# Experts in table order: dense dots against the whole first table, a grid of picks, and the second table by row

### What is the reference?

```python
D_MODEL, SEQ, PEER_HEADS, PEER_NKEYS, PEER_TOPK, PEER_BLOCK = 1024, 1024, 8, 128, 16, 128   # 16384 experts
def peer(h, w_query, sub_keys, u_tab, v_tab):
    hb_all = h.reshape(-1, PEER_BLOCK, D)
    def one_block(hb):
        q = (hb @ w_query).reshape(PEER_BLOCK, PEER_HEADS, 2, PEER_QDIM // 2)
        s = jnp.einsum('thpd,hpnd->thpn', q, sub_keys).astype(jnp.float32)
        s_half, i_half = lax.top_k(s, PEER_TOPK)
        cand = s_half[..., 0, :, None] + s_half[..., 1, None, :]
        cand_s, cand_i = lax.top_k(cand.reshape(PEER_BLOCK, PEER_HEADS, PEER_TOPK * PEER_TOPK), PEER_TOPK)
        i1 = jnp.take_along_axis(i_half[..., 0, :], cand_i // PEER_TOPK, axis=-1)
        i2 = jnp.take_along_axis(i_half[..., 1, :], cand_i % PEER_TOPK, axis=-1)
        expert = i1 * PEER_NKEYS + i2
        gate = jax.nn.softmax(cand_s, axis=-1)
        act = jax.nn.gelu(jnp.einsum('tpkd,td->tpk', u_tab[expert], hb).astype(jnp.float32),
                          approximate=False) * gate
        return jnp.einsum('tpk,tpkd->td', act.astype(v_tab.dtype), v_tab[expert])
```

### What does the change do?

The first table is laid out transposed in 32 blocks of 4 x 128 experts and is loaded whole; TensorE multiplies every expert's row with all 128 tokens (`dots_pe`), ScalarE applies the GELU. VectorE turns each token's picks into two one-hot matrices of 128 x 128, one scaled by the gate, and a product of them gives the token's grid of gates over the 128 x 128 experts (`grid_pe`); grid times activated dots is the weight of each expert for each token. A row of the second table is gathered only for an expert whose weights over the 128 tokens are not all zero (an index out of bounds is skipped), 128 experts by one gather, and the output is the sum of 128 products of a 128 x 128 weight tile with gathered rows (`values_pe`). The stages ahead of the experts keep their code, apart from semaphores that are shared. The diff, cut to its core:

```diff
-HEAD_J = PEER_TOPK
+LATER = 3840
 NJ = PEER_HEADS * PEER_TOPK
+N_EXPERTS = NKEYS * NKEYS
+UB = 4
+BLOCKS = NKEYS // UB
...
+        XA = Region(RT).take(NKEYS // 2, P)
+        XB = Region(RW).take(NKEYS // 2, P)
+        BLOCK_W = UB * D
+        late_rows = own_rows[:, D:4 * D]
+        D_BUFS = 3 * D // (UB * P)
+        early = [late_rows[:, i * UB * P:(i + 1) * UB * P] for i in range(D_BUFS)]
+        y_sum = rows[:, ROW_G1, :]
+        HALF_B = BLOCKS // 2
+        def x_block(b):
+            x = XA if b < HALF_B else XB
+            return x[:, UB * (b % HALF_B):UB * (b % HALF_B + 1), :].rearrange("p c t -> p (c t)")
...
+        u_places = [Region(at).take(BLOCK_W) for at in
+                    (RT, RT + BLOCK_W, RH + 2 * D, RX, RX + H4 * (HIST + S), RT + 2 * BLOCK_W)]
+        assert RT + 3 * BLOCK_W <= RK
+        (U_XA0, U_XA1, U_S0, U_S1, U_S2, U_S3) = range(6)
+        U_FIRST = [U_XA0, U_S0, U_XA1, U_S3, U_S1, U_S2]
+        U_RING = [U_S0, U_S3, U_S1, U_S2]
+        u_place = U_FIRST + [U_RING[i % 4] for i in range(BLOCKS - len(U_FIRST))]
...
+        VSLOTS = 16
+        v_slots = [u_places[V_ORDER[i // 4]][:, (i % 4) * D:(i % 4 + 1) * D] for i in range(VSLOTS)]
...
+        GROUPS = P // 4
+        U_BY_GROUP = {5 * i + 4: HALF_B + i for i in range(D_BUFS)}
+        U_LATE = HALF_B + D_BUFS
+        EXP_AT = HALF_B - 3
...
+        def load_u(sp, b):
+            k = u_place[b]
+            if u_before[b] is not None:
+                sp.wait_ge(u_mm, u_before[b] + 1)
+            sp.dma_start(u_places[k], ut[b]).then_inc(u_in[k], 16)
...
         def gather_pool(pool):
-            for j in range(NJ):
-                if j % HEAD_J == 0:
-                    pool.wait_ge(idx_done, j // HEAD_J + 1)
-                if j == FREE_SLOTS:
-
-                    pool.wait_ge(*released[seg0["query"] + 1])
-                if j == EARLY_SLOTS:
-
-                    pool.wait_ge(*released[seg0["query"] + 3])
-                if j >= RING:
-
-                    pool.wait_ge(y_mm, j - RING + 1)
-                row = bass.IndirectOffsetOnAxis(ap=idx[:, j:j + 1], axis=0)
-                if j < NJ - SPLIT:
-                    pool.indirect_dma_start(out=ring[j % RING], out_offset=None, in_=uv_tab[:, :], in_offset=row
-                                            ).then_inc(row_in[j % RING], 16)
-                else:
-                    row = bass.IndirectOffsetOnAxis(ap=half_idx[:, 0, j - NJ + SPLIT:j - NJ + SPLIT + 1], axis=0)
-                    pool.indirect_dma_start(out=ring[j % RING][:, 0:D], out_offset=None, in_=half_rows, in_offset=row
-                                            ).then_inc(row_in[j % RING], 16)
-            for n in range(SPLIT):
-                row = bass.IndirectOffsetOnAxis(ap=half_idx[:, 1, n:n + 1], axis=0)
-                pool.indirect_dma_start(out=ring[(NJ - SPLIT + n) % RING][:, D:2 * D], out_offset=None, in_=half_rows,
-                                        in_offset=row).then_inc(late_v[n], 16)
-
-        def finish_pool(pool):
+            for c in range(NKEYS):
+                if c % (NKEYS // 2) == 0:
+                    pool.wait_ge(idx_done, c // (NKEYS // 2) + 1)
+                if c < VSLOTS:
+                    if c % 4 == 0:
+                        pool.wait_ge(u_mm, BLOCKS - 4 + c // 4 + 1)
+                elif c % 2 == 0:
+                    pool.wait_ge(v_mm, c - VSLOTS + 2)
+                row = bass.IndirectOffsetOnAxis(ap=idx[:, c:c + 1], axis=0)
+                pool.indirect_dma_start(out=v_slots[c % VSLOTS], out_offset=None, in_=v_rows[:, :], in_offset=row,
+                                        bounds_check=N_EXPERTS - 1, oob_is_err=False).then_inc(v_in[c % VSLOTS // 2], 16)
...
+        def query_pe(pe, h):
+            w = weights(pe, seg0["query"] + h // 2)
+            if h >= 2:
+                pe.wait_ge(q_out, h - 1)
+            for x in range(2):
...
+        def dots_pe(pe, b):
+            pe.wait_ge(u_in[u_place[b]], u_from[u_place[b]] + 16 * u_use[b])
+            if b >= 2:
+                pe.wait_ge(u_out, b - 1)
+            w = u_places[u_place[b]].rearrange("p (c k n) -> p c k n", c=UB, k=KC)
+            for c in range(UB):
+                for kc in range(KC):
+                    ins = pe.matmul(u_bank(b)[:, c * P:(c + 1) * P], w[:, c, kc, :], h2T[:, kc, :], start=(kc == 0),
+                                    stop=(kc == KC - 1))
+            ins.then_inc(u_mm, 1)
+        def grid_pe(pe, g):
+            pe.wait_ge(oh_done, g + 1)
+            if g >= 4:
+                pe.wait_ge(gb_done, g - 3)
+            elif g == 0:
+                pe.wait_ge(sel_out, 1)
+            for i in range(4):
+                ins = pe.matmul(g_bank(g)[:, i * P:(i + 1) * P], oh1[g % 2][:, i, :], oh2[g % 2][:, i, :], start=True,
+                                stop=True)
+            ins.then_inc(g_mm, 1)
+        def values_pe(pe, c):
+            if c == 0:
+                pe.wait_ge(ga_done, GROUPS)
+                pe.wait_ge(row_done, N_ROWS + 2)
+            elif c >= NKEYS // 2 and c % UB == 0:
+                pe.wait_ge(x_mul, c // UB - HALF_B + 1)
+            if c % 2 == 0:
+                pe.wait_ge(v_in[c % VSLOTS // 2], 32 * (c // VSLOTS + 1))
+            for hf in range(2):
+                ins = pe.matmul(bank(hf), x_tile(c), v_slots[c % VSLOTS][:, hf * HALF:(hf + 1) * HALF], start=(c == 0),
+                                stop=(c == NKEYS - 1))
+                if c == NKEYS - 1 and hf == 0:
+                    ins.then_inc(v_mm, 1)
+            ins.then_inc(v_mm, 1)
+        def experts_pe(pe):
+            query_pe(pe, 0)
+            for h in range(PEER_HEADS):
+                if h + 1 < PEER_HEADS:
+                    query_pe(pe, h + 1)
+                scores_pe(pe, h)
+                dots_pe(pe, h)
+            for b in range(PEER_HEADS, HALF_B):
+                dots_pe(pe, b)
+            pe.wait_ge(sel_done, 1)
+            pe.wait_ge(q_out, PEER_HEADS)
+            for i in range(3):
+                ins = pe.transpose(bank(4)[:, i * P:(i + 1) * P], sel[:, i, :], ident[:, :])
+            ins.then_inc(sel_mm, 1)
+            for g in range(GROUPS):
+                grid_pe(pe, g)
+                if g in U_BY_GROUP:
+                    dots_pe(pe, U_BY_GROUP[g])
+            for b in range(U_LATE, BLOCKS):
+                dots_pe(pe, b)
+            for c in range(NKEYS):
+                values_pe(pe, c)
...
+            def dots_out(b):
+                act.wait_ge(u_mm, b + 1)
+                if b < HALF_B:
+                    to = x_block(b)
+                else:
+                    to = early[(b - HALF_B) % D_BUFS]
+                    if b >= U_LATE:
+                        act.wait_ge(x_mul, b - U_LATE + 1)
+                act.activation(to, u_bank(b), ACT.Gelu).then_inc(u_out, 1)
+            def grid_out(g):
+                act.wait_ge(ga_done, g + 1)
+                act.activation(XB[:, :, 4 * g:4 * g + 4], g_bank(g).rearrange("p (t c) -> p c t", t=4)[:, NKEYS // 2:, :],
+                               ACT.Copy).then_inc(gb_done, 1)
+            query_out(0)
+            for h in range(PEER_HEADS):
+                if h + 1 < PEER_HEADS:
+                    query_out(h + 1)
+                scores_out(h)
+                dots_out(h)
+            for b in range(PEER_HEADS, HALF_B):
+                if b == EXP_AT:
+                    act.wait_ge(c_dif, PEER_HEADS)
+                    act.activation(ce[:, :], ce[:, :], ACT.Exp).then_inc(c_exp, 1)
+                dots_out(b)
+            act.wait_ge(sel_mm, 1)
+            act.activation(selT[:, :, :], bank(4)[:, 0:3 * P].rearrange("p (i n) -> p i n", i=3), ACT.Copy
+                           ).then_inc(sel_out, 1)
+            for g in range(GROUPS):
+                grid_out(g)
+                if g in U_BY_GROUP:
+                    dots_out(U_BY_GROUP[g])
+            for b in range(U_LATE, BLOCKS):
+                dots_out(b)
 
...
-                step(dve.tensor_reduce(picked[:, :, :], eq, AX.X, ALU.add))
+                step(dve.tensor_reduce(sel[:, 0:2, o], eq, AX.X, ALU.add))
...
-                    dve.tensor_tensor_reduce(out=junk[j % 2], in0=uv[:, 0:D], in1=h2, scale=1.0, scalar=0.0,
-                                             op0=ALU.mult, op1=ALU.add, accum_out=dots[:, j:j + 1]
-                                             ).then_inc(dot_done, 1)
...
+            for h in range(PEER_HEADS):
+                search(h)
+            by_head = ce[:, :].rearrange("p (h k) -> p h k", h=PEER_HEADS)
+            dve.wait_ge(c_exp, 1)
+            step(dve.tensor_reduce(gs[:, :], by_head, AX.X, ALU.add))
+            step(dve.reciprocal(gs[:, :], gs[:, :]))
+            dve.tensor_tensor(sel[:, 2, :].rearrange("p (h k) -> p h k", h=PEER_HEADS), by_head,
+                              gs[:, :].unsqueeze(2).broadcast_to([P, PEER_HEADS, PEER_TOPK]), ALU.mult
+                              ).then_inc(sel_done, 1)
```

(183 more changed lines are left out.)

114 lines of the change are left out of this document (16 added, 98 removed).

### What does the profiler show before the change?

One profiled execution on the slowest core, in us unless ns is written; L12 is line 12 of the kernel. 1 busy time (PEld: TensorE's weight loads), 2 busy tenths in 40 slices (PEclk: granted clock), 3 DMA queues, 4 the chain that ended last, 5 costly groups with the idle time before them and its releaser, 6 DMA issues.

```text
span 927.7 us, 9296 instructions; the slowest of 8 cores (916.2 to 927.7 us)
## 1 busy us (share of the span) xinstructions
PE 730.4 (79%) x3114; PEld 461.8 (50%) x3114; DVE 518.0 (56%) x1186; ACT 328.5 (35%) x740; POOL 260.5 (28%) x278
## 2 busy tenths in 40 slices
PE   2589999589788999999999878577575758387576
PEld 1486645245458999897767823222222223132222
DVE  0654589678346666644426386564747474654434
ACT  3423788166763544314423213121211212031111
POOL 5002011101053746520000444334342315242320
PEclk9699999879887999969999978978787969898998
DMA  7985444733050000002035899999999999999994
GB/s 233 334 258 183 158 136 153 245 101 114 0 181 1 24 2 2 1 1 86 7 136 183 285 329 336 337 335 334 336 339 318 336 336 336 331 342 339 329 332 189
DMA packets 41057, 193.81 MB, mean 209 GB/s; under 512 B 5105, under 2 KB 5361, under 8 KB 23601
## 3 DMA queue, kind: packets, MB, share of 16 engines
q0 software_dynamic: 23408, 151.27, 48.5%
q1 hardware_dynamic: 17602, 41.94, 14.0%
HBM read 192.67 MB, written 0.52 MB: 208 GB/s over the span
## 4 chain that ended last, share of the span: by engine, by line
PE 43%; DMA 28%; DVE 18%; ACT 6%; issue 4%; POOL 0%; SPq 0%; POOLq 0%; DVEq 0%; ACTq 0%
DMA arena<-uv_tab,idx 23%; PE pair L1728 10%; PE pair L1248 5%; PE pair L1227 5%; PE pair L1967 4%; DVE own_rows L660 3%; PE pair L1682 3%; PE pair L548 3%; DVE arena L712 3%; DMA arena<-w_rows 3%; DMA arena<-x 2%; PE pair L1550 2%; PE pair L1503 1%; PE pair L1468 1%; PE pair L1279 1%
## 5 line engine op out<-in xcount | busy, mean ns | idle before, releaser
L1728 PE MATMUL pair<-arena,diag 128*128 128x512 f32 x512 | 266.1, 677 | 125.1 <-ACT diag L1758 125.1
L1728 PEld LDWEIGHTS pair<-arena,diag 128*128 128x128 f32 x512 | 107.2, 217 | 283.4 <-ACT diag L1758 163.7
L1837 DVE CUSTOM_DVE_ANT_0 arena<-arena 128x1024 f32<-128x1024 f32 x128 | 155.8, 1224 | 161.1 <-DMA arena<-uv_tab,idx 161.0
L1652 POOL DMA_INDIRECT arena<-uv_tab,idx x126 | 139.0, 1103 | 334.9 <-PE pair L1728 219.3
L1967 PE MATMUL pair<-arena 128*128 128x512 f32 (+1 forms) x368 | 142.8, 547 | 0.0
L1758 ACT ACTIVATE diag<-ident,act 128x128 f32<-128x128 f32 x128 | 45.4, 395 | 200.8 <-DVE act L1824 192.6
L1967 PEld LDWEIGHTS pair<-arena 128*128 128x128 f32 x368 | 65.5, 194 | 70.4 <-issue 70.4
L1165 POOL TENSOR_TENSOR arena<-arena,level 128x512 f32<-128x512 f32 x56 | 71.4, 1297 | 100.7 <-PE pair L1227 55.9
L660 DVE SCALAR_TENSOR_TENSOR own_rows<-arena,c_sb,own_rows 128x256 f32<-128x256 f32 x128 | 62.0, 485 | 12.5 <-DMA arena<-w_rows 8.4
L1227 PE MATMUL pair<-arena 128*128 128x64 f32 x384 | 53.2, 295 | 7.4 <-DVE arena L999 3.7
L1227 PEld LDWEIGHTS pair<-arena 128*128 128x128 f32 x384 | 51.7, 214 | 9.1 <-DVE arena L999 4.5
(11 more groups left out here) (299 smaller groups left out, 901.8 us busy)
## 6 DMA issues: line engine op xcount, KB each, us to landing
arena<-w_rows POOLq DMA_DIRECT2D x32, 512.0 KB, 4.7
arena<-w_in SPq DMA_DIRECT2D x6, 2048.0 KB, 12.5
arena<-w_mod SPq DMA_DIRECT2D x8, 1024.0 KB, 32.6
arena<-w_query SPq DMA_DIRECT2D x4, 2048.0 KB, 8.8
arena<-x SPq DMA_DIRECT2D x2, 2048.0 KB, 16.2
arena<-w_out SPq DMA_DIRECT2D x2, 2048.0 KB, 8.2
arena<-uv_tab,idx POOLq DMA_INDIRECT x126, 26.1
own_rows<-w_first SPq DMA_DIRECT2D x1, 1840.0 KB, 27.9
```

Source lines behind the costliest of these rows:

```text
L1652: pool.indirect_dma_start(out=ring[j % RING], out_offset=None, in_=uv_tab[:, :], in_offset=row).then_inc(row_in[j % RING], 16)
L1728: ins = pe.matmul(bank(hf), diag[j % 4][:, :], uv[:, D + hf * HALF:D + (hf + 1) * HALF], start=(j == 0), stop=(j == NJ - 1))
L1837: dve.tensor_tensor_reduce(out=junk[j % 2], in0=uv[:, 0:D], in1=h2, scale=1.0, scalar=0.0, op0=ALU.mult, op1=ALU.add, accum_out=dots[:, j: ...
```

### How long did it take before?

| | |
|---|---|
| time, median of 3 runs | 934.28 us (931.78 to 935.29) |
| profiled execution, slowest core: span | 927.7 us (cores 916.2 to 927.7) |
| TensorE busy | 730.4 us (79%) |
| VectorE busy | 518.0 us (56%) |
| ScalarE busy | 328.5 us (35%) |
| GpSimd busy | 260.5 us (28%) |
| bytes moved by DMA | 193.81 MB, of them 151.27 MB by software queues |
| chain that ended last | PE 43%, DMA 28% (gathered rows 23%), DVE 18% |
| granted TensorE clock, mean of core 6 | 0.895 |

### What was predicted before the run?

It took DMA to bound the expert stage before and TensorE after: 509 us of records from 496.9 reach 1006, waits (20, 4), handing over (5) and tail (6) give a span of 1041, plus 6.6 makes 1047 us, range 1025 to 1085.

### Did it help?

The kernel now needs 15.0% more time.

The changed kernel takes 1073.53 us (1072.19 to 1076.48, 5 runs) where the one before took 934.28 us in runs beside it (930.48 to 935.77): slower by the ratio 1.150, 95% interval 1.147 to 1.154. The profiled execution has a span of 1071.2 us on its slowest core, core 2; the eight cores lie between 1047.5 and 1071.2.

What follows compares the result with a forecast made beforehand.

Steps and rivals of the forecast that it cites:

- What bounds the stage, before and after: Expert stage: bound by DMA before (share 1.00 at 332 GB/s while rows are gathered), by TensorE after, with 509 us of work.
- Queries, scores and 16 blocks of dots: Start of the expert stage: queries and scores 32 us, then dots at 7.1 us a block, about 146 us in all.
- The searches of VectorE: Start of the expert stage: about 80 us of VectorE work, claimed to hide behind 16 blocks of dots.
- Loads and gathers stay under TensorE: Expert stage: a block loads in 6.3 us against 7.1 of dots, a gather takes at most 1.6 against 1.7.
- The grid stage: Products of one-hots with interleaved dots: 29 us of grid, 43 of six blocks, 20 of waits for VectorE, 92 in all.
- The five microseconds that the sum had for handing over: Expert stage: a term of about 5 us for handing over, added to TensorE's work.
- The maxima and the late blocks: Late dots: two maxima over 8,192 columns, about 9 us each, stall the late blocks by 4; 75 us in all.
- Values 220 us and a tail of 6: End of the expert stage: 512 records with the second table take 220 us, then a tail of 6.
- The step from span to time: Whole kernel: the time was claimed to be some 6.6 us more than the span of 1041.
- TensorE's clock: TensorE's products: record times taken at full clock, 0.112 us for 128 columns and 0.429 us for 512.
- The way in which the time might have ended not slower: Dots: back to back at half the queries' record time, 114 us less, about 933 us; faster 0.02, same 0.02.

### Why the time rose by 139 us, and what the prediction had right and wrong

**The main cause: the expert stage moved from DMA to TensorE, and TensorE's work there is longer than the DMA time that it replaced.** Before, the stage ran from the first query product at 496.9 us to the end at 927.7, 431 us. The DMA share was 0.94 over the whole stage and 1.00 while gathers ran (700 to 800 us), and TensorE was 299 us busy: its products with the second table hid under the gathers. The whole stage before, core 6 (busy us and count of PE, PEld, DVE, ACT, POOL; granted clock, DMA share, GB/s):

```profile
496.90:927.70 430.80, 298.99 (x800) 139.51 (x800) 237.86 (x631) 85.21 (x235) 145.56 (x132) 0.87 0.94 318
```

After, TensorE makes 2,048 records of dots (at 0.112 us, 229 us), 256 of the grid (29 us), 512 of values (219 us) and the queries and scores (32 us), about 509 us one after another at the full clock. The value products are as many as before; what is new is the dots and the grid, and the DMA time that was freed hides nothing. With the contraction of the dots cut to half, at the same loads and on the same chip, the kernel took 953.75 us where 1074.16 were measured with all records: 120.4 us for half of the dots, of which 105.0 remain between cores that kept their clock. With the loads of the first table cut to half and all products kept it took 1074.16 us, with whole loads and every row of the second table gathered (31.5 MB more than the changed kernel moves) 1072.46 on the same chip, and the changed kernel took 1073.53. Bytes no longer set the time, records do. Of the 143.5 us between the spans of the two profiles (927.7 and 1071.2), 118.2 were there also when TensorE kept its clock (1045.9 us on another chip); the other 25.3 came with a lower clock.

The prediction named 1047 us (1025 to 1085) and the measured 1073.53 lies in that range. Step by step:

- **What bounds the stage, before and after: right.** DMA before, as the trace reads; TensorE after, shown by the kernels with half of the loads, with half of the dots and with every row gathered.
- **Queries, scores and 16 blocks of dots, forecast about 146 us: right.** 146.8 us on core 2, at 7.15 us a block, the forecast record time. The searches of VectorE hid behind them: VectorE was 69.7 us busy in the 147 us in which TensorE was 146.9 busy.
- **Loads and gathers stay under TensorE: right.** TensorE waited for no block of the first table and for no gather.
- **The grid stage, forecast 29 us of grid, 43 of six blocks and 20 of waits for VectorE, 92 in all: a little low.** At the full clock it took 97.9 us, with 17.4 us of waits for the one-hots. The five microseconds that the sum had for handing over make up most of the difference. With most of the one-hots left out it took 82.7 us on a core at the full clock.
- **The maxima and the late blocks, forecast 75 us with 4 of waits: low by 3.** At the full clock 78.6 us. The wait was 5.9, which is 1.9 of the 3; the eight blocks behind it took 58.9 us where 57.2 was their time at 7.15 each. The maxima took 8.7 and 8.6 us, as forecast. (The 686 ns of a reduction over 512 columns would scale to 11; it is the 0.27 us between operations on 256 and on 512 columns that gives about 9.)
- **Values 220 us and a tail of 6: right.** 218.9 and 6.6.
- **The step from span to time, 6.6 us: wrong, it is 1.8.** The 6.6 set the median time before (934.28 us) against the span of another execution (927.7). In one and the same execution the changed kernel took 1072.96 us and its slowest core 1071.2, and on the other chip 1047.68 and 1045.9. So the agreement of 1047 with the 1047.56 measured at the full clock is partly luck: the forecast span of 1041 was 5 us short, and this term was 5 us too large.
- **TensorE's clock, taken as full throughout: wrong, and this is the miss between 1047 and 1073.** On core 2 the granted clock was 0.81 in nearly every stretch from 668 to 828 us, between the two levels of 1.2 and 2.4 GHz, and a block of dots took 8.53 us instead of 7.15. It was 0.82 already between 300 and 425 us, ahead of the change, where the profile before had 0.93 on that core. The same code measured again, on a chip where the kernel before took 930.56 us, had no such stretch in its profile and took 1047.56 us. The parts can be read on the slowest cores of its two profiles, with spans of 1071.2 and 1045.9: with the lower clock the first block of dots starts 7.2 us later (512.3 to 505.1), the grid stage is 9.6 us longer (107.5 to 97.9), the stretch to the end of the dots 8.2 us longer (86.7 to 78.6), and the rest is equal within 0.2. That is the whole difference of 25.3 us. The last two parts are read from blocks at 8.53 us against 7.15. That the clock makes the first part too is likely and not shown: on the other chip, where all eight cores had a clock of 1.00 from 325 to 375 us, the first blocks still start anywhere from 496.8 to 505.1 us.

What lowers the clock stays open. It is not only the waits of TensorE in the grid stage: with most of the one-hots left out TensorE waited only 3.0 us for VectorE on core 7, and two of the eight cores still fell to 0.81 in the late blocks. It is not the loads: with half of them six of eight fell. With half of the products no core held 0.81 in the grid stage or behind it. That would suit a limit on what the dense products draw, but a run with dots on zeros, meant to test it, was made on a chip where the profile of the unchanged products had no fall either, so it is not shown. The Trainium skill, page "TensorE: Matmul & The Clock Gate", section "Part 1: The HAM clock gate", states a third level of 13/16 (0.812), set by a peak-current limit for a whole die and dependent on the data. The level agrees with the 0.81 here. That it takes the whole die does not: cores went in pairs. In the profile after, cores 2 and 3 stood at 0.77 to 0.81 in every window of 25 us from 675 to 825, and cores 0 and 1 of the same die at 0.86 to 1.00.

The way in which the time might have ended not slower, dots at half the record time of the queries, did not come about: 64 records of dots took 7.15 us, twice the 3.57 us of 32 records of queries, and 576 of them in a row 64.33 us, the same each.

### What carries over to other kernels?

Trading sparse gathers for dense products pays only if TensorE's idle time in the stage covers the new products: here TensorE had 132 of 431 us idle and the new products take 258 (dots 229, grid 29), so the new order needs 509 us of records, a sum that the record times of two existing products give before anything is built. Once another engine is the limit, saving bytes is worth nothing: neither half of the first table nor the skipped rows of the second (31.5 of 67 MB) moved the time. Where eight cores run dense products for hundreds of microseconds, keep room in the forecast for a granted clock of 0.81; here the same kernel took 1073.53 us in one set of runs and 1047.56 us in another.

### What did the runs show of the hardware that was not expected?

- The granted clock has a level of 0.81 that holds without idle time of TensorE. A window of core 2 of the changed kernel in which TensorE was all but always busy:

```profile
778.00:832.00 54.00, 53.52 (x393) 53.55 (x394) 7.42 (x13) 4.51 (x8) 4.35 (x4) 0.80 0.63 213
```

  The 64 records of a block take 8.53 us at it against 7.15 at the full clock, 1.19 times as long.
- It comes on pairs of neighbouring cores, not on a die at once: in the late blocks on 2, 3, 6 and 7 in the profile after, on 2 to 7 with half of the loads (6 and 7 from 675 us on, 4 and 5 from 700), on 6 and 7 with most one-hots left out, on 0, 1, 4 and 5 with every row gathered. On the chip where the changed kernel took 1047.56 us no core had it there in its profile, nor in that of the kernel with dots on zeros.
- All eight cores ran dots at a clock of 1.00 from 500 to 625 us in every profile with all dots, ahead of the stretch in which some fell.
- With every row gathered, 128 rows of 4 KB by one gather, the DMA share from 900 to 950 us was 0.98 at 303 GB/s, beside 332 GB/s for rows of 8 KB before, while TensorE was busy for 50.00 of 50 us.
